# Experts in pairs in the mixture-of-experts stage: one selection gathers for two experts, and the second expert's first gate/up stands before the first's last down projection

## The chip, the cores and the metric

One core of a Trainium2 chip runs the whole kernel. The metric is the device time in microseconds of one execution of it; lower is better. The profile is of one execution more, taken by the hardware profiler.

## What is computed

The reference is a trunk of two residual layers over 256 tokens of width 1024 (a mixing block with a state-space branch and a stick-breaking attention branch, a cross attention, a feed-forward block) and a last RMSNorm, all in float32. The change touches the feed-forward block of layer 1 alone, where each token goes to two of eight experts:

```python
def swiglu(u, w_gate, w_up, w_down):
    return (jax.nn.silu(u @ w_gate) * (u @ w_up)) @ w_down

def moe_ffn(u, w_router, w_gate, w_up, w_down):
    logits = (u @ w_router).astype(jnp.float32)
    top_val, top_idx = lax.top_k(logits, TOP_K)
    top_w = jax.nn.softmax(top_val, axis=-1)
    combine = jnp.sum(jax.nn.one_hot(top_idx, N_EXPERTS, dtype=jnp.float32) * top_w[..., None],
                      axis=-2).astype(u.dtype)
    out = jnp.zeros_like(u)
    for e in range(N_EXPERTS):
        out = out + combine[..., e:e + 1] * swiglu(u, w_gate[e], w_up[e], w_down[e])
    return out
```

The inner width of an expert is 2816.

## The kernel before

**Splitting.** Every float32 operand is held as two float32r parts, `hi` (a rounded copy) and `lo` (the rest), and a product is three matmuls, hi·hi + lo·hi + hi·lo (`three`, lines 1330 to 1332). Weights come from HBM in units of 128x2048 (1 MB). SP loads them (line 330 in the expert stage, 337 at its end) into a ring of `RAW_E` = 7 slots, each load as soon as VectorE has finished the unit seven before. ScalarE copies a unit to `whi` (`split_e`, line 793), VectorE subtracts to make `wlo` (line 1278), and TensorE uses both; `whi` and `wlo` have `HL` = 3 slots, so ScalarE may write unit u only when TensorE has used unit u - 3 (`unit_used`).

**A visit.** The expert stage is a hardware loop over `n_visits`; a visit is one expert with up to 128 of its tokens, and there is a second round over the experts if any has more than 128. In the profiled execution there are 8 visits. For a visit VectorE builds `sel`, a 0/1 matrix of token by slot (`select`, line 1196, 128x128 for each of the two token tiles). TensorE multiplies the tokens (`mt_hi`, `mt_lo`) by it (`gather`, lines 1740 and 1741: 8 feature blocks x 2 token tiles x hi and lo = 32 matmuls of 128 columns), into PSUM banks 6 and 7. `gathered` (ScalarE line 769, VectorE line 1249) splits the two banks into `ue_hi` and `ue_lo`, which lie in the memory of `o_hi` and `o_lo` and have those names in the profile.

The inner width goes in `CH` = 11 chunks of 256. A chunk has three units: two for gate and up (`gate_up_e`, 12 matmuls each, tokens stationary, 512 moving columns) and one for down (`down_e`, 12 matmuls of 512 columns into banks 4 and 5, summed over all chunks of the expert). Between them come SiLU (ScalarE line 810), the product with up (`act_f`, VectorE line 1288, written to `sbw`), its transposition (`turn_e`, TensorE line 1772) and the split of that into `hT_hi` and `hT_lo` (lines 820 and 1301).

**The order by hand.** `steps(i, c)` writes TensorE's order: first half of gate/up of the next chunk, transposition of this one, second half of gate/up, down of this one. At the end of a visit there is no next chunk: `gather_next` gathers for the next visit ahead of the last two downs, and the last down is followed by the next visit's gate/up. The result of a visit is scaled and split by `y_half` (ScalarE line 775, VectorE line 1257, once the last down is through), then scattered back with the transposed selection (`scatter`, lines 1748 and 1749) in four pieces during the first chunk of the next visit: two before `steps(0, 0)`, two as `scatter_rest` inside it. VectorE adds each piece to `h` (`add_y`, line 1264). After the adds, `slots_of_this` transposes `sel` (line 1806) and picks the routing weights of the slots (line 1809), which ScalarE copies out (lines 804 and 806). VectorE then may overwrite `sel` for the next visit; it does so in chunk 2. ScalarE, VectorE and SP each have an order of their own that goes with this, every engine is strictly in order, and they meet only at semaphores. Line 797 is a one-element SiLU at the top of a visit that draws the activation table load. When the loop is over, the last result is scattered, two pieces and two more (wait on `e_add`), and the last RMSNorm follows.

Of the kernel before, what the change touches and what calls it, by code (L numbers as in the profile page):

```python
# [33 lines left out]
P = 128  # L34
# [21 lines left out]
PASS = NE * EU  # L56
AHEAD = 3
# [52 lines left out]
NNORM = 5  # L110


def trunk(nc, x, mem, units, w_dt, w_router, gains, convw, rows, ffn_row, final_row, out):
    ctx = ExitStack()
    with ctx:
# [35 lines left out]
        o_lo = sb("o_lo", [P, 4, S], F32R)  # L151

        h = sb("h", [P, NT, D])
        xn = sb("xn", [P, NT, D])
        xc = sb("xc", [P, CT, S])
# [6 lines left out]
        sel = sb("sel", [P, NT, P], F32R, over="gb")  # L162
# [32 lines left out]
        rank2 = sb("rank2", [P, NT, 2 * NE + 1])  # L195
        mask2 = sb("mask2", [P, NT, 2 * NE + 1])
# [32 lines left out]
        ue_hi = o_hi[:, :, :].rearrange("p a (b c) -> p (a b) c", c=P)  # L229
        ue_lo = o_lo[:, :, :].rearrange("p a (b c) -> p (a b) c", c=P)  # L230
# [87 lines left out]
        def _(sp):  # L318
# [53 lines left out]
            n_visits = sp.value_load(visits_i[0:1, 0:1], min_val=NE, max_val=2 * NE)  # L372
            with sp.If(n_visits > NE):
# [91 lines left out]
        def _(act):  # L465
# [300 lines left out]
            def gathered(count, r):  # L766

                act.wait_ge(ue_ps, count)
                act.activation(ue_hi[:, 4 * r:4 * r + 4, :], ps[:, 6 + r, :].rearrange("p (a b) -> p a b", a=4),
                               ACT.Copy).then_inc(ue_hi_out, 1)  # L770
# [8 lines left out]
            n_visits = act.value_load(visits_i[0:1, 0:1], min_val=NE, max_val=2 * NE)  # L779
# [4 lines left out]
            with act.Fori(0, n_visits) as n:  # L784
                slots = [act.snap((n * EU + (RAW + s)) % RAW_E) for s in range(RAW_E)]

                def split_e(j):
                    act.wait_ge(landed[(MOE0 + j) % NSEM], n * (16 * EU // NSEM) + 16 * ((MOE0 + j) // NSEM + 1))
                    act.wait_ge(unit_used, n * EU + (MOE0 + j - HL + 1))
# [5 lines left out]


                act.activation(silu_one[:, :], one[:, 0:1], ACT.Silu)
                for c in range(CH):
                    if c:
                        split_e(3 * c + 2)  # L800
                    if c == 1:

                        act.wait_ge(selT_ps, n + 1)
                        act.activation(selT[:, :], ps[:, 6, 0:S], ACT.Copy).then_inc(selT_out, 1)
                        act.wait_ge(w_ps, n + 1)
                        act.activation(wslot[:, :], ps[:, 7, 0:1], ACT.Copy).then_inc(w_out_s, 1)
                    act.wait_ge(unit_used, n * EU + (MOE0 + up_unit(c) + 1))
                    if c >= 2:
                        act.wait_ge(e_act, n * CH + (c - 1))
# [9 lines left out]
                    act.wait_ge(e_turn, n * CH + (c + 1))  # L819
# [4 lines left out]
                split_e(EU)  # L824
                split_e(EU + 1)
                y_half(n * EU + (MOE0 + EU))
                split_e(EU + 2)

            i = DEPTH * NNORM
            for t in range(NT):  # L830
                act.wait_ge(e_add, n_visits * 4 + (2 * t + 3))
# [5 lines left out]
        def _(dve):  # L837
# [398 lines left out]
            select(slice(0, 1))  # L1236
            dve.wait_ge(r_count, 1)
            link(dve.tensor_reduce(visits[:, 0:1], ps[:, 5, 0:NE], AX.X, ALU.max))
            link(dve.tensor_scalar(visits[:, 1:2], visits[:, 0:1], 128.5, float(NE), ALU.is_gt, ALU.mult))
            link(dve.tensor_scalar(visits[:, 2:3], visits[:, 1:2], float(NE), None, ALU.add))  # L1240
# [5 lines left out]
            def gathered(count, r):  # L1246

                dve.wait_ge(ue_hi_out, count)
                dve.tensor_tensor(out=ue_lo[:, 4 * r:4 * r + 4, :],  # L1249
                                  in0=ps[:, 6 + r, :].rearrange("p (a b) -> p a b", a=4),  # L1250
                                  in1=ue_hi[:, 4 * r:4 * r + 4, :].bitcast(F32),
# [16 lines left out]
            n_visits = dve.value_load(visits_i[0:1, 0:1], min_val=NE, max_val=2 * NE)  # L1268
            for r in range(2):
                gathered(r + 1, r)  # L1270
            y_half(1)
            feed(MOE0 + AHEAD - 1)
            with dve.Fori(0, n_visits) as n:
                slots = [dve.snap((n * EU + (RAW + s)) % RAW_E) for s in range(RAW_E)]

                def split_e(j):
                    dve.wait_ge(hi_made, n * EU + (MOE0 + j + 1))
# [4 lines left out]
                for c in range(CH):  # L1282
                    if c:
                        split_e(3 * c + 2)
                    dve.wait_ge(e_silu, n * CH + (c + 1))
                    if c >= 2:
                        dve.wait_ge(e_turn, n * CH + (c - 1))
                    dve.tensor_tensor(out=act_f[:, c % 2, :], in0=sg[:, c % 2, :], in1=ps[:, c % 2, 256:512],
                                      op=ALU.mult).then_inc(e_act, 1)
                    if c == 0:  # L1290
                        add_y(n * 4 + 1, 0)
                        add_y(n * 4 + 2, 1)
                    if 3 * c + 3 < EU:
                        split_e(3 * c + 3)
                    if c and 3 * c + 4 < EU:
                        split_e(3 * c + 4)
                    if c == CH - 1:
                        for r in range(2):
                            gathered(2 * n + (r + 3), r)
                    dve.wait_ge(e_hi, n * CH + (c + 1))  # L1300
# [10 lines left out]
                split_e(EU)  # L1311
                split_e(EU + 1)
                y_half(n + 2)
                split_e(EU + 2)
            for i in range(4):
                add_y(n_visits * 4 + (i + 1), i)
# [10 lines left out]
        def _(pe):  # L1327
# [404 lines left out]
            def gather(selected):  # L1732

                pe.wait_ge(sel_made, selected)
                for r in range(2):
# [17 lines left out]
            gather(2)  # L1753
            pe.wait_ge(r_done, 1)
            n_visits = pe.value_load(visits_i[0:1, 0:1], min_val=NE, max_val=2 * NE)
            with pe.Fori(0, n_visits) as n:
                def gate_up_e(chunk, unit, j, par, which, wait_bank):
# [171 lines left out]
```

## Time and profile before

| | us |
|---|---|
| runs of the kernel before | 1629.25, 1632.27, 3285.4 (median 1632.27) |
| the profiled execution, its own time | 1629.45 |
| its span in the profile | 1627.4 |
| TensorE (PE) busy | 1579.0 (97%) |
| VectorE (DVE) busy | 1218.8 (75%) |
| ScalarE (ACT) busy | 1024.1 (63%) |
| DMA, mean over the span | 250 GB/s |

The span runs from the first instruction to the last; the execution's own time lies 2.05 us above it. Matmuls are pipelined: one of 512 columns has a duration of about 0.39 us in the records but the next starts 0.23 us after it, so costs on TensorE are read from starts, not from durations. "PEld" is TensorE's loading of the stationary operand. The expert stage lies from about 805 to 1620 us.

### The profile page before, as it was taken

The numbers are of one execution on the slowest core, as the hardware profiler recorded it, in microseconds if no ns is written. First come the engines' busy times: TensorE is split into PE (matmuls) and PEld (weight loads), VectorE is DVE, ScalarE is ACT, GpSimd is POOL, SyncE is SP. The second block draws the span as 40 slices with busy tenths as digits, with TensorE's granted clock in tenths as the row PEclk, the third lists the DMA queues.
The fourth block names the chain that finished last, engine by engine and source line by source line (L and its number), as shares of the span: only waits on it lengthen the run. The fifth ranks groups of instructions, "written<-read, shape, count | busy, mean of one in ns | idle before, by whom it ended". The sixth has DMA issues, their size and how long they took to land.

```text
span 1627.4 us, 24929 instructions
## 1 busy us (share of the span) xinstructions
PE 1579.0 (97%) x9234; PEld 1380.3 (85%) x9234; DVE 1218.8 (75%) x1098; ACT 1024.1 (63%) x1023; POOL 87.7 (5%) x84
## 2 busy tenths in 40 slices
PE   7999999999998999999699999999999999999997
PEld 6899999899998899999588888888888888888885
DVE  4596765555445596765688898988989889898887
ACT  5773645544445673645367777777777777777775
POOL 2112100000000121100200000000000000000000
PEclk9999999999999999999799999999999999999998
DMA  6334553354554335553389899997999989899893
GB/s 253 122 129 182 177 197 139 136 203 179 183 180 152 108 130 181 181 181 130 128 315 376 307 366 346 353 371 307 363 352 345 374 310 373 326 363 371 299 377 137
DMA packets 57224, 406.92 MB, mean 250 GB/s; under 512 B 6848, under 2 KB 6976, under 8 KB 8272
## 3 DMA queue, kind: packets, MB, share of 16 engines
q1 hardware_dynamic: 56304, 402.92, 65.8%
q0 software_dynamic: 864, 3.21, 0.6%
q8 instruction: 40, 0.66, 0.2%
q14 instruction: 16, 0.13, 0.0%
HBM read 405.06 MB, written 1.05 MB: 250 GB/s over the span
## 4 chain that ended last, share of the span: by engine, by line
PE 87%; DVE 6%; ACT 4%; issue 1%; DMA 0%; POOL 0%; SPq 0%; DVEq 0%; ACTq 0%; POOLq 0%
PE ps L1330 27%; PE ps L1332 26%; PE ps L1331 26%; DVE wlo L1278 2%; DVE wlo L844 1%; PE ps L1741 1%; PE ps L1772 1%; ACT whi L793 1%; PE ps L1740 1%; PE ps L1541 1%; PE ps L1397 1%; DVE h L1264 1%; ACT whi L474 0%; DMA raw<-units 0%; PE ps L1457 0%
## 5 line engine op out<-in xcount | busy, mean ns | idle before, releaser
L1278 DVE TENSOR_TENSOR wlo<-raw_e,whi 128x2048 fp32r<-128x2048 f32 x264 | 604.4, 2292 | 73.7 <-ACT whi L793 64.0
L793 ACT ACTIVATE whi<-raw_e 128x2048 fp32r x264 | 505.1, 1916 | 50.9 <-PE ps L1332 50.9
L844 DVE TENSOR_TENSOR wlo<-raw,whi 128x2048 fp32r<-128x2048 f32 x115 | 273.5, 2385 | 133.0 <-ACT whi L474 132.8
L1330 PE MATMUL ps<-whi,o_hi 128*128 128x512 f32 x736 | 296.4, 403 | 3.5 <-DVE o_lo L1249 1.6
L474 ACT ACTIVATE whi<-raw 128x2048 fp32r<-128x2048 f32 x115 | 219.9, 1916 | 112.4 <-PE ps L1332 110.6
L1332 PE MATMUL ps<-wlo,o_hi 128*128 128x512 f32 x736 | 288.8, 392 | 0.0
L1331 PE MATMUL ps<-whi,o_lo 128*128 128x512 f32 x736 | 287.7, 391 | 0.0
L1330 PE MATMUL ps<-u_hi,whi 128*128 128x256 f32 x960 | 274.5, 286 | 1.3 <-DVE wlo L844 1.0
L1331 PE MATMUL ps<-u_hi,wlo 128*128 128x256 f32 x960 | 271.8, 283 | 0.0
L1332 PE MATMUL ps<-u_lo,whi 128*128 128x256 f32 x960 | 271.7, 283 | 0.0
L1330 PEld LDWEIGHTS ps<-u_hi,whi 128*128 128x128 f32 x960 | 184.2, 192 | 7.5 <-issue 4.1
L1331 PEld LDWEIGHTS ps<-u_hi,wlo 128*128 128x128 f32 x960 | 184.2, 192 | 0.4
L1332 PEld LDWEIGHTS ps<-u_lo,whi 128*128 128x128 f32 x960 | 184.2, 192 | 0.0
L1330 PE MATMUL ps<-whi,hT_hi 128*128 128x512 f32 x440 | 173.1, 393 | 1.2 <-DVE wlo L1278 0.5
L1331 PE MATMUL ps<-whi,hT_lo 128*128 128x512 f32 x440 | 171.4, 390 | 0.0
L1332 PE MATMUL ps<-wlo,hT_hi 128*128 128x512 f32 x440 | 171.3, 389 | 0.0
L1330 PEld LDWEIGHTS ps<-whi,o_hi 128*128 128x128 f32 x736 | 138.8, 189 | 34.3 <-DVE wlo L1278 4.3
L1332 PEld LDWEIGHTS ps<-wlo,o_hi 128*128 128x128 f32 x736 | 138.7, 188 | 30.6
L1331 PEld LDWEIGHTS ps<-whi,o_lo 128*128 128x128 f32 x736 | 139.1, 189 | 27.0
L1330 PEld LDWEIGHTS ps<-whi,hT_hi 128*128 128x128 f32 x440 | 82.6, 188 | 18.3 <-DVE wlo L1278 1.9
L1332 PEld LDWEIGHTS ps<-wlo,hT_hi 128*128 128x128 f32 x440 | 82.6, 188 | 17.6
L1331 PEld LDWEIGHTS ps<-whi,hT_lo 128*128 128x128 f32 x440 | 82.7, 188 | 16.3
(283 smaller groups left out, 2028.2 us busy)
## 6 DMA issues: line engine op xcount, KB each, us to landing
raw_e<-units SPq DMA_DIRECT2D x267, 1024.0 KB, 5.1
raw<-units SPq DMA_DIRECT2D x115, 1024.0 KB, 4.8
xtok<-mem POOLq DMA_DIRECT2D x2, 1024.0 KB, 5.5
h<-x SPq DMA_DIRECT2D x2, 512.0 KB, 4.5
out<-xn SPq DMA_DIRECT2D x2, 512.0 KB, 2.6
xc<-ffn_row POOLq DMA_DIRECT2D x1, 512.0 KB, 4.4
xc<-final_row POOLq DMA_DIRECT2D x1, 512.0 KB, 4.9
wdt<-w_dt SPq DMA_DIRECT2D x1, 64.0 KB, 5.5
```

The source lines that it names most:

```text
L474: act.activation(whi[:, u % HL, :], raw_at(u), ACT.Copy).then_inc(hi_made, 1)
L793: act.activation(whi[:, (MOE0 + j) % HL, :], raw_e[:, bass.ds(slots[j % RAW_E], 1), :], ACT.Copy).then_inc(hi_made, 1)
L844: dve.tensor_tensor(out=wlo[:, u % HL, :], in0=raw_at(u), in1=whi[:, u % HL, :].bitcast(F32), op=ALU.subtract).then_inc(lo_made, 1)
L1264: dve.tensor_tensor(out=h[:, i // 2, c], in0=h[:, i // 2, c], in1=ps[:, 6 + i % 2, :], op=ALU.add).then_inc(e_add, 1)
L1278: dve.tensor_tensor(out=wlo[:, (MOE0 + j) % HL, :], in0=raw_e[:, bass.ds(slots[j % RAW_E], 1), :], in1=whi[:, (MOE0 + j) % HL, :].bitcast( ...
L1330: pe.matmul(o, a_hi, b_hi, start=start, stop=False)
L1331: pe.matmul(o, a_lo, b_hi, start=False, stop=False)
L1332: return pe.matmul(o, a_hi, b_lo, start=False, stop=stop)
L1397: ins = pe.transpose(ps[:, 2 + r, S * k + P * t:S * k + P * t + P], xn[:, t, P * f:P * f + P], ident[:, :])
L1541: ins = pe.matmul(ps[:, 6 + a // 8, HD * (a % 8):HD * (a % 8) + HD], decay[:, a, :], xdt[:, c, HD * a:HD * a + HD], start=True, stop=True)
L1740: pe.matmul(o, mt_hi[:, t, f:f + P], sel[:, t, :], start=(t == 0), stop=False)
L1741: ins = pe.matmul(o, mt_lo[:, t, f:f + P], sel[:, t, :], start=False, stop=(t == 1))
```

## The change

Two experts make one run of 22 chunks. The loop is over `n_pairs` (4 in place of 8 visits). `sel` holds two selections side by side, and a gather matmul has 256 moving columns, 128 slots of each of the pair's experts. A gather writes four banks in two halves: for the first pair banks 2, 3, 6 and 7, inside the loop banks 6 and 7 twice: the first half ahead of the transposition of chunk 21, the second half between the last two downs, after the first half was read out. `ue_hi` moves into the memory of `xn`, and `ue_lo` takes that of both `o_hi` and `o_lo`. The units in HBM are put in the new order. In the middle of a pair, the second expert's first gate/up (chunk 11) stands before the first one's last down (chunk 10); `y_half`, the scatters, the adds and `slots_of` of the first expert follow in chunks 11 to 13, and the select for the next pair (now four instructions) moves to chunk 14.

```diff
+CH2 = 2 * CH
+EU2 = 2 * EU
+PAIR_Y = 3 * CH + 2
+FIRST_BANKS = (2, 3, 6, 7)
+NEXT_BANKS = (6, 7, 6, 7)
...
-            for r in range(2):
-                gathered(r + 1, r)
+            for b in range(4):
+                gathered(b + 1, b, FIRST_BANKS[b])
             y_half(MOE0)
...
-                for c in range(CH):
+                for c in range(CH2):
                     if c:
                         split_e(3 * c + 2)
                     if c == 1:
+                        slots_out(m * 2 + 1)
+                    if c == CH + 2:
+                        slots_out(m * 2 + 2)
...
                     act.activation(sg[:, c % 2, :], ps[:, c % 2, 0:256], ACT.Silu).then_inc(e_silu, 1)
-                    if 3 * c + 3 < EU:
+                    if 3 * c + 3 < EU2:
                         split_e(3 * c + 3)
-                    if c and 3 * c + 4 < EU:
+                    if c == CH:
+                        y_half(m * EU2 + (MOE0 + PAIR_Y))
+                    if c and 3 * c + 4 < EU2:
                         split_e(3 * c + 4)
-                    if c == CH - 1:
-                        for r in range(2):
-                            gathered(2 * n + (r + 3), r)
+                    if c == CH2 - 1:
+                        for b in range(2):
+                            gathered(m * 4 + (b + 5), b, 6 + b)
...
-                split_e(EU)
-                split_e(EU + 1)
-                y_half(n * EU + (MOE0 + EU))
-                split_e(EU + 2)
+                split_e(EU2)
+                for b in range(2, 4):
+                    gathered(m * 4 + (b + 5), b, 4 + b)
+                split_e(EU2 + 1)
+                y_half(m * EU2 + (MOE0 + EU2))
+                split_e(EU2 + 2)
...
             def select(column):
                 for t in range(NT):
-                    dve.tensor_scalar(sel[:, t, :], iota[:, :], rank2[:, t, column],
-                                      mask2[:, t, column], ALU.is_equal, ALU.mult).then_inc(sel_made, 1)
+                    for v in range(2):
+                        c = column(v)
+                        dve.tensor_scalar(sel[:, t, v, :], iota[:, :], rank2[:, t, c],
+                                          mask2[:, t, c], ALU.is_equal, ALU.mult).then_inc(sel_made, 1)
...
                     if c:
                         split_e(3 * c + 2)
+                    if c == CH + 1:
+                        add_y(m * 8 + 5, 0)
+                        add_y(m * 8 + 6, 1)
...
+                    if c in (0, CH + 1):
+                        add_y(m * 8 + (3 if c == 0 else 7), 2)
+                        add_y(m * 8 + (4 if c == 0 else 8), 3)
                     if c == 0:
-                        add_y(n * 4 + 3, 2)
-                        add_y(n * 4 + 4, 3)
                         split_e(4)
-                    if c == 2:
-                        dve.wait_ge(w_ps, n + 1)
-                        select(bass.ds(n + 1, 1))
+                    if c == CH + 3:
+                        dve.wait_ge(w_ps, m * 2 + 2)
+                        select(lambda v: bass.ds(m * 2 + (v + 2), 1))
...
-            def gather(selected):
-                pe.wait_ge(sel_made, selected)
-                for r in range(2):
-                    for k in range(4):
-                        f = P * (4 * r + k)
-                        o = ps[:, 6 + r, P * k:P * k + P]
+            def gather(half, banks):
+                for b in (2 * half, 2 * half + 1):
+                    for k in range(2):
+                        f = P * (2 * b + k)
+                        o = ps[:, banks[b], 2 * P * k:2 * P * k + 2 * P]
                         for t in range(NT):
-                            pe.matmul(o, mt_hi[:, t, f:f + P], sel[:, t, :], start=(t == 0), stop=False)
-                            ins = pe.matmul(o, mt_lo[:, t, f:f + P], sel[:, t, :], start=False, stop=(t == 1))
+                            pe.matmul(o, mt_hi[:, t, f:f + P], sel[:, t, :, :], start=(t == 0), stop=False)
+                            ins = pe.matmul(o, mt_lo[:, t, f:f + P], sel[:, t, :, :], start=False, stop=(t == 1))
                     ins.then_inc(ue_ps, 1)
...
                 def gather_next():
-                    pe.wait_ge(selT_out, n + 1)
-                    pe.wait_ge(w_out_s, n + 1)
-                    gather(2 * n + 4)
-                    turn_e(CH - 1, 0)
+                    pe.wait_ge(selT_out, m * 2 + 2)
+                    pe.wait_ge(w_out_s, m * 2 + 2)
+                    pe.wait_ge(sel_made, m * (2 * NT) + 4 * NT)
+                    gather(0, NEXT_BANKS)
+                    turn_e(CH2 - 1, 1)
...
+                pe.wait_ge(ue_lo_out, m * 4 + 2)
+                gate_up_e(0, MOE0, 0, 0, 0, 0, False)
+                pe.wait_ge(ue_lo_out, m * 4 + 4)
+                gate_up_e(0, MOE0 + 1, 1, 0, 1, 0, False)
+                scatter_first(0)
+                steps(0, 0, 0, before_up=lambda: scatter_rest(0), before_down=lambda: slots_of(0), first=True, start=True)
+                steps(0, 1, 0)
+                with pe.Fori(1, CH // 2) as i:
+                    steps(i, 0, 0)
+                    steps(i, 1, 0)
+                steps(CH // 2, 0, 1, stop=True)
+                steps(CH // 2, 1, 1, before_down=lambda: scatter_first(1), start=True)
+                steps(CH // 2 + 1, 0, 1, before_up=lambda: scatter_rest(1), before_down=lambda: slots_of(1))
+                steps(CH // 2 + 1, 1, 1)
+                with pe.Fori(CH // 2 + 2, CH - 1) as i:
+                    steps(i, 0, 1)
+                    steps(i, 1, 1)
+                steps(CH - 1, 0, 1, before_down=gather_next)
+                pe.wait_ge(ue_lo_out, m * 4 + 6)
+                gather(1, NEXT_BANKS)
+                down_e(CH2 - 1, MOE0 + EU2 - 1, 2, 1, False, True)
```

## Rows read from the trace of the kernel before

**Rows 1.** The chain that ended last, shares of the span by engine.
```profile
PE 87%; DVE 6%; ACT 4%; issue 1%; DMA 0%; POOL 0%; SPq 0%; DVEq 0%; ACTq 0%; POOLq 0%
```

**Rows 2.** Stretches: length, busy PE, PEld, DVE, ACT, POOL, PEclk, DMA share, GB/s.
```profile
1009.20:1108.80 99.60, 99.35 (x467) 82.03 (x467) 88.27 (x64) 73.59 (x62) 0.00 (x0) 1.00 0.92 353
...
1032.00:1100.00 68.00, 68.00 (x308) 55.85 (x308) 61.21 (x43) 50.73 (x41) 0.00 (x0) 1.00 0.98 379
```

**Rows 3.** Timeline (start, duration, engine, line), TensorE: the same point, eight chunks apart.
```profile
1034.91 0.48 PE L1330 MATMUL ps<-whi,o_hi 128*128 128x512 f32 x1
...
1102.38 0.48 PE L1330 MATMUL ps<-whi,o_hi 128*128 128x512 f32 x1
```

**Rows 4.** Timeline, TensorE: first matmul of a gather, and the transposition behind it.
```profile
1005.73 0.22 PE L1740 MATMUL ps<-sel,m_hi 128*128 128x128 f32 x1
...
1009.25 0.40 PE L1772 MATMUL ps<-ident,sbw 128*128 128x128 f32 x2
```

**Rows 5.** Timeline, TensorE, layer 0: 6 of 512 columns, 47 of 256; two slow ones.
```profile
665.28 0.39 PE L1330 MATMUL ps<-whi,u_hi 128*128 128x512 f32 x1
...
666.64 0.28 PE L1330 MATMUL ps<-o_hi,whi 128*128 128x256 f32 x1
...
672.27 0.28 PE L1332 MATMUL ps<-o_lo,whi 128*128 128x256 f32 x1
...
792.78 0.42 PE L1332 MATMUL ps<-u_lo,wr_hi 128*8 128x256 f32 x1
793.00 0.42 PE L1330 MATMUL ps<-u_hi,wr_hi 128*8 128x256 f32 x1
```

**Rows 6.** Timeline, VectorE and ScalarE beside the gather of Rows 4.
```profile
1007.61 0.41 DVE L1288 TENSOR_TENSOR sbw<-sbw,ps 128x256 f32<-128x256 f32 x1
1007.66 0.60 ACT L769 ACTIVATE o_hi<-ps 128x512 fp32r<-128x512 f32 x1 [1.35 <-PE ps L1741]
...
1008.29 0.69 DVE L1249 TENSOR_TENSOR o_lo<-ps,o_hi 128x512 fp32r<-128x512 f32 x1 [0.27 <-ACT o_hi L769]
```

**Rows 7.** Timeline: a weight split, and TensorE around the end of the scatters.
```profile
1023.11 2.29 DVE L1278 TENSOR_TENSOR wlo<-raw_e,whi 128x2048 fp32r<-128x2048 f32 x1 [0.47 <-ACT whi L793]
...
1024.96 0.40 PE L1749 MATMUL ps<-u_lo,selT 128*128 128x512 f32 x1
1025.45 0.49 PE L1330 MATMUL ps<-whi,o_hi 128*128 128x512 f32 x1
```

**Rows 8.** Timeline, VectorE: the last two adds of a visit, and its select.
```profile
1025.65 1.28 DVE L1264 TENSOR_TENSOR h<-h,ps 128x512 f32<-128x512 f32 x2
...
1045.27 0.59 DVE L1196 TENSOR_SCALAR sel<-iota,rank,mask 128x128 fp32r<-128x128 f32 x2
```

**Rows 9.** Into the stage: VectorE's first select, TensorE's first unit, stretches as in Rows 2.
```profile
804.30 0.60 DVE L1196 TENSOR_SCALAR sel<-iota,rank,mask 128x128 fp32r<-128x128 f32 x2
...
813.70 0.79 PE L1330 MATMUL ps<-whi,o_hi 128*128 128x512 f32 x1 [1.60 <-DVE o_lo L1249]
...
805.00:809.00 4.00, 3.96 (x19) 3.99 (x19) 2.84 (x5) 0.27 (x1) 0.00 (x0) 0.50 1.02 428
...
818.00:820.00 2.00, 2.00 (x8) 1.56 (x8) 0.00 (x0) 0.00 (x0) 0.00 (x0) 0.83 0.81 262
```

**Rows 10.** Out of the stage: VectorE's split of the last result, TensorE's first scatter.
```profile
1613.79 1.28 DVE L1257 SCALAR_TENSOR_TENSOR u_lo<-ps,wslot,u_hi 128x1024 fp32r<-128x1024 f32 x1
...
1615.34 0.49 PE L1748 MATMUL ps<-u_hi,selT 128*128 128x512 f32 x1 [3.12 <-DVE u_lo L1257]
```

**Rows 11.** ScalarE at the top of a visit: table load, and first SiLU.
```profile
1018.11 1.28 ACT L797 ACT_TABLE_LOAD   x1
...
1020.61 0.38 ACT L810 ACTIVATE sbw<-ps 128x256 f32<-128x256 f32 x1 [1.00 <-PE ps L1332]
```

**Rows 12.** DMA: SP's waits from 909 to 1609; queues and issues from 1100 to 1600.
```profile
SPq L330 <- DVE wlo L1278: 516.3, 224, 6.1
...
q14 instruction: 1, 0.01, 0.0%
...
raw_e<-units SPq DMA_DIRECT2D x164, 1024.0 KB, 5.0
```

More of the change, by code:

```diff
@@ L1267, in _ @@
             dve.wait_ge(r_done, 1)
[L1268 to L1270 removed]
+            n_pairs = dve.value_load(visits_i[0:1, 0:1], min_val=NE // 2, max_val=NE)
+            for b in range(4):
+                gathered(b + 1, b, FIRST_BANKS[b])
             y_half(1)
             feed(MOE0 + AHEAD - 1)
[L1273 to L1274 removed]
+            with dve.Fori(0, n_pairs) as m:
+                slots = [dve.snap((m * EU2 + (RAW + s)) % RAW_E) for s in range(RAW_E)]
                 def split_e(j):
[L1277 removed]
+                    dve.wait_ge(hi_made, m * EU2 + (MOE0 + j + 1))
                     dve.tensor_tensor(out=wlo[:, (MOE0 + j) % HL, :], in0=raw_e[:, bass.ds(slots[j % RAW_E], 1), :],
@@ L1752, in _, with gate_up_e @@
             pe.wait_ge(ut_lo, NT)
-            gather(2)
+            pe.wait_ge(sel_made, 2 * NT)
+            gather(0, FIRST_BANKS)
+            gather(1, FIRST_BANKS)
             pe.wait_ge(r_done, 1)
-            n_visits = pe.value_load(visits_i[0:1, 0:1], min_val=NE, max_val=2 * NE)
-            with pe.Fori(0, n_visits) as n:
-                def gate_up_e(chunk, unit, j, par, which, wait_bank):
-                    pe.wait_ge(lo_made, n * EU + (unit + 1))
+            n_pairs = pe.value_load(visits_i[0:1, 0:1], min_val=NE // 2, max_val=NE)
+            with pe.Fori(0, n_pairs) as m:
+                def gate_up_e(chunk, unit, j, par, half, expert, wait_bank):
+                    pe.wait_ge(lo_made, m * EU2 + (unit + 1))
                     if wait_bank:
-                        pe.wait_ge(e_act, n * CH + (chunk - 1))
+                        pe.wait_ge(e_act, m * CH2 + (chunk - 1))
                     for k in range(4):
-                        a = 4 * which + k
-                        ins = three(ps[:, par, :], ue_hi[:, a, :], ue_lo[:, a, :],
+                        a = 4 * half + k
+                        ins = three(ps[:, par, :], ue_hi[:, a, expert, :], ue_lo[:, a, expert, :],
                                     w(whi, MOE0 + j, k, 0, 512, 512), w(wlo, MOE0 + j, k, 0, 512, 512),
@@ L1769, in turn_e @@
                 def turn_e(chunk, par):
[L1770 removed]
+                    pe.wait_ge(e_act, m * CH2 + (chunk + 1))
                     for f in range(2):
@@ L1783, in down_e, with steps @@
                     ins.then_inc(unit_used, 1)
-                    return ins
-                def steps(i, c, before_up=None, before_down=None, start=False):
-                    gate_up_e(i * 2 + (c + 1), i * 6 + (MOE0 + 3 * c + 2), 2, (c + 1) % 2, 0, not start or c)
+                def steps(i, c, expert, before_up=None, before_down=None, first=False, start=False, stop=False):
+                    gate_up_e(i * 2 + (c + 1), i * 6 + (MOE0 + 3 * c + 2), 2, (c + 1) % 2, 0, expert, not first)
                     turn_e(i * 2 + c, c)
@@ L1877, in ffn_units, with pair_units, both @@
         return out + [dn[CH - 1]]
-    def expert_units(g, u, d):
-        def both(c, half):
+    def pair_units(g, u, d, experts):
+        def both(e, c, half):
             r = (512 * half, 512 * half + 512)
-            two = np.stack([blocks(m, r, 256 * c, 256, 1024).reshape(P, 4, 256) for m in (g, u)], 2)
+            two = np.stack([blocks(m[e], r, 256 * c, 256, 1024).reshape(P, 4, 256) for m in (g, u)], 2)
             return two.reshape(P, UNIT)
-        dn = [blocks(d, (256 * c, 256 * c + 256), 0, D) for c in range(CH)]
-        out = [both(0, 0), both(0, 1)]
-        for c in range(CH - 1):
-            out += [both(c + 1, 0), both(c + 1, 1), dn[c]]
-        return out + [dn[CH - 1]]
+        chunks = [(e, c) for e in experts for c in range(CH)]
+        dn = [blocks(d[e], (256 * c, 256 * c + 256), 0, D) for e, c in chunks]
+        out = [both(*chunks[0], 0), both(*chunks[0], 1)]
+        for i, (e, c) in enumerate(chunks[1:]):
+            out += [both(e, c, 0), both(e, c, 1), dn[i]]
+        return out + [dn[-1]]
     out = [mix_unit(0, *m) for m in MIX] + ffn_units(i["ffn_w_gate"][0], i["ffn_w_up"][0], i["ffn_w_down"][0])
     out += [mix_unit(1, *m) for m in MIX]
-    for e in range(NE):
-        out += expert_units(i["moe_w_gate"][0, e], i["moe_w_up"][0, e], i["moe_w_down"][0, e])
+    for e in range(0, NE, 2):
+        out += pair_units(i["moe_w_gate"][0], i["moe_w_up"][0], i["moe_w_down"][0], (e, e + 1))
     assert len(out) == NUNITS
```

150 lines of the change are left out of this document (73 added, 77 removed).

## The prediction

> **What bounds the kernel now.** I read the chain of waits first: 87% of the path that ended last is TensorE [rows 1]. Then the stretches: in one visit of 99.6 us TensorE is busy 99.35, at the full clock (granted 1.00, 2.4 GHz), VectorE 88.3 and ScalarE 73.6 [rows 2]. The reader is to see that TensorE has no idle time that a reordering could take back; what counts is how many matmul starts a visit has, and how often VectorE, at 89%, is a moment late.
>
> So I cost TensorE by starts. Six matmuls of 512 columns take 666.64 - 665.28 = 1.36 us, 0.227 each [rows 5]. Eight chunks take 1102.38 - 1034.91 = 67.47 us, 8.43 each [rows 3]; 36 x 0.227 = 8.17 is matmuls and 0.27 the transposition with what it costs the next start. A gather of 32 matmuls of 128 columns takes 1009.25 - 1005.73 = 3.52 us, 0.110 each [rows 4]. A visit is thus 11 x 8.43 + 3.52 + 8 scatters x 0.227 (1.8) + about 1.0 for the slots + 0.3 for one late weight split = 99.4, which agrees with the stretch. The late split: after the last scatter of a visit the next matmul starts 1025.45 - 1024.96 = 0.49 us later in place of 0.23, because VectorE's split began at 1023.11 and took 2.29 [rows 7]. That is 0.26 us a visit.
>
> DMA: in the middle of a visit the share is 0.98 at 379 GB/s [rows 2]. It is still no bound: SP waited 516 us of 700 for VectorE to free a slot, and a unit lands 5.0 us after its issue [rows 12], while seven slots are about 20 us of work.
>
> **The change, part by part.**
>
> *The wide gather.* In layer 0, 47 starts of float32r matmuls with 256 moving columns, each with its own 128x128 weight load as in the gather, take 672.27 - 666.64 = 5.63 us, 0.120 each [rows 5]. So twice the columns cost 9% more a matmul. A pair needs 32 x 0.120 = 3.83 us in place of 2 x 3.52 = 7.04: 3.21 saved, and four pairs run inside the loop (the last gathers for nobody, as the last visit did): **-12.8 us**. Bounds: nothing saved, if the cost went with columns (0.220 each), and -13.5 if it were no dearer than the narrow one. I take 0.120, the row of the same shape.
>
> *First gate/up ahead of the last down, in mid-pair.* No matmul goes. Before, the transposition of the last chunk already had a down between it and its use, and no stall stands there in the timeline; so by itself this is worth 0. What could be late is the PSUM turnover: down 10 ends, then ScalarE's `y_half` and VectorE's (1.28 [rows 10]) must have read banks 4 and 5 before down 11. Between the two downs stand a first half of gate/up, a transposition and a second half, 2.72 + 0.27 + 2.72 = 5.7 us, against about 0.3 + 1.0 + 0.4 + 1.3 = 3 on the readers' side. It hides. Bound: 0 to +1 us a pair if another split gets ahead of it.
>
> *The transposition of chunk 21.* Here is a new wait. Before, the whole gather (3.52 us) covered the path from gate/up through SiLU to the product on VectorE, which ran from 1007.61 to 1008.02, 2.3 us after the gather began at 1005.73 [rows 4, 6]. Now half a gather stands there, 16 x 0.120 = 1.92 us, so TensorE is ready at +1.92 and can go at about +2.43: **+0.5 us a pair, +2.0 in all**. Behind it in TensorE's queue are down 20 and the second half of the gather; nobody else waits for it except ScalarE's `hT_hi`, which has 2.7 us of down 20 to hide in. The second half waits for the two evictions of the first: ScalarE 0.60, VectorE 0.69 each [rows 6], done about 3.8 us after the gather began, against 5.4 for its turn. Hidden. Bounds 0 to +1 a pair.
>
> *Adds and slots of the first expert.* At chunk 12 VectorE has to do, in order: split 38, two adds, product, split 39, split 40, `hT_lo`, two adds (0.64 each [rows 8]), and `slots_of` on TensorE waits for the last. Before, the unit 4 split came behind the adds; now split 40 stands ahead. Walked with 2.25 us a split, 0.35 a small one and 0.64 an add, VectorE is done 24.7 us after the chunk that ends with down 10 began, and TensorE arrives at 24.5: +0.3 us a pair, **+1.2**; behind it waits down 12. Bounds 0 to +2 a pair; VectorE's slack is all that hides it.
>
> *Select of four.* Two cost 0.59 us [rows 8] and no stall followed. Four cost 1.2; the next split then comes 0.6 later than in an undisturbed chunk, where it is 0.6 to 0.7 early: +0.1 a pair, **+0.4**.
>
> *The turn of the pair.* ScalarE now does two evictions between the splits of units 66 and 67, VectorE also. My walk has unit 67's split ready when TensorE wants it, and units 68 and 69 late by 0 to 0.15: the late split of 0.26 stays once a pair at about 0.2, and goes once (the mid-pair walk has 1 us of slack for unit 39). 4 x 0.2 - 8 x 0.26 = **-1.3**. One table load (1.28 us, with 1.00 idle behind it [rows 11]) a pair instead of two: off the path, 0.
>
> *Into the stage.* VectorE makes four selections in place of two: +0.6 us [rows 9] before TensorE can begin. The gather runs at granted clock 0.50 (1.2 GHz) [rows 9], and there a matmul of 256 columns starts every 0.213 us [rows 5], as a narrow one did (6.87 us / 32), so it takes 6.8 us either way and ends near 812.5. Before, TensorE then stood 1.60 us for VectorE's second split and began its first unit at 813.70 [rows 9]. Now the first half is split while the second is gathered, and the unit begins at 812.5: **-1.2**. Bounds -4 (below) to +0.6.
>
> *Out of the stage.* The last `y_half` of VectorE began at 1613.79 and TensorE's first scatter at 1615.34, 3.12 us idle [rows 10]. Now two evictions (0.60 each on ScalarE) push the split ahead of `y_half` back by about 0.9: **+0.9**.
>
> SP and POOL issue the same transfers in the same places; only the order of the units in HBM changes.
>
> Sum: -12.8 + 2.0 + 1.2 + 0.4 - 1.3 - 1.2 + 0.9 = -10.8 us against the profiled execution of 1629.45 (span 1627.4 and 2.05 around it): 1618.7. The undisturbed runs shown are 1629.25 and 1632.27, middle 1630.8, or 1.3 above that execution; I put the median at **1620**. The median shown, 1632.27, is the middle of three with one far out.
>
> **Rivals.**
>
> *The clock comes up earlier.* In 805 to 809 TensorE was busy 3.96 of 4.00 us and stayed at 0.50; it reached full in 818 to 820, some 5 us after the first dense unit began at 813.70 [rows 9]. If the wide gather counts as the units did, the rise comes at about 810.5: the rest of the gather at 0.120 and both units at 0.227 end near 817.3, where my forecast has 820.3: 3 us less, **1617**. Against: the narrow gather, just as busy, lifted nothing. 12%.
> The Trainium skill, "TensorE: Matmul & The Clock Gate", Part 1, says that the half rate is the default and sustained activity releases it; by that alone the gather at 805 should already have done so, and the trace does not agree.
>
> *VectorE falls behind further than walked.* Each boundary has 0 to 0.7 us of slack in my walk, from rounded numbers. If each of the eight comes out 0.7 late: +5.6, **1625.5**. For: a split late already. Against: the extra work on TensorE roughly pays for VectorE's. 15%.
>
> *Instructions must be fetched again at each turn of the loop; this is the case on the slower side.* ScalarE's and VectorE's loop bodies double (ScalarE from about 62 to 124 busy instructions). Between 1100 and 1600 us only one instruction packet was moved, so the present bodies stay on the chip [rows 12]. If the doubled ones do not, the branch back stands for a transfer at three turns. ScalarE has 1.0 us of idle there [rows 11]; the first SiLU, its product and the next split, already just in time, are behind it. With a landing of 5.0 us [rows 12], 3 x 4.0 = 12 us: the gain is gone, **1632**; with two fetches in a row or a queue ahead of them 3 x 9, 1647. It decides from 10.8 / 3 + 1.0 = 4.6 us a fetch on. 6%.
> The Trainium skill, "Runtime: NRT & Kernel Launch", Instruction fetch mechanics, states this rule: a taken branch whose target lies outside the two blocks held forces a fetch by DMA. One packet in 500 us over five back branches shows that this trace has no such miss; for the longer body no run here can tell yet.
>
> *The wide gather is no cheaper*, that is, the columns cost 0.220 in 256-column form too. Then only the stalls are left: 1620 + 12.8 = **1633**. Against it 47 rows at 0.120. 3%.
>
> **How the numbers follow.** Forecast (1616.5 to 1623 with its own bounds) 62%, clock 12%, VectorE 15%, fetch 6%, no cheaper 3%, something else 2%. The range reaches down to 1614 (clock, and no new stall) and up to 1629 (VectorE late at every boundary by 1 us). A measurement of this kernel can tell about 2% from no change, 32 us; the gain is 0.7%. Faster by over 2% asks for 22 us more than all gathers together cost: 0.02. Slower by over 2% asks for the dearest form of the fetch case and more: 0.02. The rest, 0.96, is within.
>
> **What would show it.** Gather matmuls, 160 in place of 288, spaced 0.12 and 1.92 us a half in the loop; a pair of about 196.4 us where two visits take 199.0 (twice 99.5); a wait of TensorE before the transposition of chunk 21 of about 0.5 us, released by VectorE's product; the first unit at about 812.5; a wait of up to 0.5 before the slots in mid-pair. The forecast is wrong if a pair takes 199 or more, if instruction packets appear between the pairs, or if TensorE waits for VectorE's weight splits more than 1 us a pair.

## The result and the profile after

| | us |
|---|---|
| the kernel before, median of its runs | 1631.35 (1629.25 to 3285.4) |
| the changed kernel, median of 4 runs | 1610.29 (1608.92 to 1612.2) |
| ratio, 95% interval | 0.9875 (0.9863 to 0.9888) |
| profiled execution: own time, span | 1609.85, 1608.1 |

The change is worth 1.25%, some 20 us. That is under the 2% that I called tellable, but clear of its interval, and twice the forecast: 1610.3 lies below the range of 1614 to 1629. The span fell by 19.3 us. One run of the kernel before, 3285.4 us, is in a state far slower than the others and is left out of the ratio.

The page of the changed kernel: the chain by engine, and the issues of the weight units (KB each, median us to landing).

```profile
PE 88%; DVE 5%; ACT 4%; issue 2%; DMA 0%; POOL 0%; SPq 0%; DVEq 0%; ACTq 0%; POOLq 0%
...
raw_e<-units SPq DMA_DIRECT2D x267, 1024.0 KB, 6.1
```

TensorE is the path as before [rows 1]. DMA was no bound before [rows 12], and still is none: SP waited 429 us of the 592 from 1000 to 1592 for VectorE to free a slot.

I cut the time at three points, all starts of TensorE's matmuls: the first scatter (the entry ends), the start of the last down's last matmul (1611.83 and 1592.40), and the end.

| us | before | after | difference |
|---|---|---|---|
| span's start to first scatter | 821.62 | 816.99 | -4.6 |
| first scatter to last down's last start | 790.2 | 775.4 | -14.8 |
| from there to the end | 15.6 | 15.7 | +0.1 |
| span | 1627.4 | 1608.1 | -19.3 |

**The entry.** Stretches of the changed kernel (length, busy PE, PEld, DVE, ACT, POOL, granted clock, DMA share, GB/s) and three starts: first gather matmul, first unit, first scatter.

```profile
805.00:809.00 4.00, 3.14 (x15) 3.07 (x16) 3.86 (x10) 0.60 (x1) 0.00 (x0) 0.50 1.01 426
809.00:811.50 2.50, 2.50 (x21) 2.50 (x21) 1.54 (x4) 1.20 (x2) 0.00 (x0) 0.92 1.02 423
```
```profile
806.24 0.55 PE L1765 MATMUL ps<-sel,m_hi 128*128 128x256 f32 x1 [0.86 <-DVE sel L1214]
...
811.53 0.40 PE L1356 MATMUL ps<-whi,xn_r 128*128 128x512 f32 x1
...
816.99 0.39 PE L1773 MATMUL ps<-u_hi,selT 128*128 128x512 f32 x1
```

Against [rows 9]: the gather begins 1.2 us later, 0.5 of it for the four selections and the rest from ahead of the stage, yet the first unit comes 2.2 us earlier and the first scatter 4.6. The granted clock is 0.92 on average in 809 to 811.5, that is, it went from 0.50 to 1.00 inside the gather, some 3 us after its first matmul; before, it rose five microseconds into the units. The first unit starts without a wait, at 0.23 us a matmul.

**The loop.** The same transposition (chunk 0) of two pairs, and the pair's end: the first gather half, the transposition of chunk 21, VectorE's product.

```profile
1015.91 0.38 PE L1799 MATMUL ps<-ident,sbw 128*128 128x128 f32 x2
...
1211.18 0.38 PE L1799 MATMUL ps<-ident,sbw 128*128 128x128 f32 x2
```
```profile
996.78 0.28 PE L1765 MATMUL ps<-sel,m_hi 128*128 128x256 f32 x1
...
999.13 0.44 PE L1799 MATMUL ps<-ident,sbw 128*128 128x128 f32 x2 [0.28 <-DVE sbw L1309]
```
```profile
998.66 0.41 DVE L1309 TENSOR_TENSOR sbw<-sbw,ps 128x256 f32<-128x256 f32 x1
```

A pair takes 195.27 us; two visits took 199.0. The half gather is 16 x 0.120 = 1.92 us, so the transposition could have started at 998.70; it started at 999.13, 0.43 late, behind a product that began at 998.66. This new wait is as forecast.

Now the two restarts of a pair. At the top of a pair, where no down stands ahead of the new expert's units:

```profile
1212.09 0.40 PE L1774 MATMUL ps<-u_lo,selT 128*128 128x512 f32 x1
1212.59 0.50 PE L1356 MATMUL ps<-whi,xn_r 128*128 128x512 f32 x1
...
1215.69 0.50 PE L1843 MATMUL ps<-comb,sel 128*128 x4
1216.34 0.50 PE L1356 MATMUL ps<-whi,hT_hi 128*128 128x512 f32 x1
```

and in mid-pair, where one does:

```profile
1121.05 0.40 PE L1774 MATMUL ps<-u_lo,selT 128*128 128x512 f32 x1
1121.29 0.39 PE L1356 MATMUL ps<-whi,xn_r 128*128 128x512 f32 x1
...
1124.24 0.50 PE L1843 MATMUL ps<-comb,sel 128*128 x4
1124.61 0.48 PE L1356 MATMUL ps<-whi,hT_hi 128*128 128x512 f32 x1
```

At the top the matmul after the scatters comes 0.50 after the one before it, and the one after the slots 0.65; in mid-pair 0.24 and 0.37. Each is 0.27 to 0.28 us of waiting for a weight split, and in mid-pair both are gone. The views of the waits say the same: weight loads of TensorE that waited for VectorE's splits (us in total, times, longest), before and after:

```profile
PEld ps L1330 <- DVE wlo L1278: 6.2, 16, 0.6
```
```profile
PEld ps L1356 <- DVE wlo L1296: 3.1, 8, 0.6
```

Sixteen times is two for each of 8 visits. I had taken one of them [rows 7] as all there was. The other stands behind the slots, in the kernel before 0.66 us from the last start to the next, where it is 0.37 in mid-pair now:

```profile
1128.04 0.50 PE L1809 MATMUL ps<-comb,sel 128*128 x4
1128.70 0.50 PE L1330 MATMUL ps<-whi,hT_hi 128*128 128x512 f32 x1 [0.16 <-DVE wlo L1278]
```

**Fetches at the turn of the loop.** From 1000 to 1580 us, three turns of the doubled loop, the queues moved

```profile
q1 hardware_dynamic: 28107, 204.57, 93.0%
q14 instruction: 1, 0.01, 0.0%
```

one instruction packet, as many as before [rows 12]. Three turns of the doubled bodies brought no fetch at each turn, and that rival is out.
The Trainium skill ("Runtime: NRT & Kernel Launch", Instruction fetch mechanics) says that a branch out of the blocks held forces a fetch; this row shows no fetch that goes with the turns.

### The profile page after: what moved, and what is told of

Same layout as the page of the kernel before. It is cut to its first block, busy times and chain, and to the rows that moved or that the text cites. A ratio compares the mean times of both kernels' runs of the same rounds, so it can differ in the third digit from the quotient of the medians.

```text
span 1608.1 us, 24591 instructions
## 1 busy us (share of the span) xinstructions
PE 1561.5 (97%) x9106; PEld 1365.2 (85%) x9106; DVE 1217.4 (76%) x1102; ACT 1019.2 (63%) x1017; POOL 87.8 (5%) x84
## 3 DMA queue, kind: packets, MB, share of 16 engines
q0 software_dynamic: 864, 3.21, 0.6%
## 4 chain that ended last, share of the span: by engine, by line
PE 88%; DVE 5%; ACT 4%; issue 2%; DMA 0%; POOL 0%; SPq 0%; DVEq 0%; ACTq 0%; POOLq 0%
PE ps L1356 27%; PE ps L1358 27%; PE ps L1357 27%; PE ps L1799 1%; DVE wlo L1296 1%; ACT whi L802 1%; DVE wlo L860 1%; PE ps L1567 1%; PE ps L1423 1%; ACT whi L482 1%; DMA raw<-units 0%; PE ps L1765 0%; PE ps L1766 0%; PE ps L1483 0%; DVE h L1282 0%
## 5 line engine op out<-in xcount | busy, mean ns | idle before, releaser
L1356 PE MATMUL ps<-whi,xn_r 128*128 128x512 f32 x704 | 281.5, 400 | 0.5
L1358 PE MATMUL ps<-wlo,xn_r 128*128 128x512 f32 x704 | 275.3, 391 | 0.0
L1357 PE MATMUL ps<-whi,o_both 128*128 128x512 f32 x704 | 274.4, 390 | 0.0
L1358 PEld LDWEIGHTS ps<-wlo,xn_r 128*128 128x128 f32 x704 | 132.1, 188 | 28.3
L1356 PEld LDWEIGHTS ps<-whi,xn_r 128*128 128x128 f32 x704 | 132.2, 188 | 27.1 <-DVE wlo L1296 2.2
L1357 PEld LDWEIGHTS ps<-whi,o_both 128*128 128x128 f32 x704 | 132.5, 188 | 25.2
```

The lines of the kernel that those rows point to most:

```text
L1356: pe.matmul(o, a_hi, b_hi, start=start, stop=False)
L1357: pe.matmul(o, a_lo, b_hi, start=False, stop=False)
L1358: return pe.matmul(o, a_hi, b_lo, start=False, stop=stop)
```

## The experiments

Four kernels on one chip came first; there the kernel before had 1630.65 us.

**The first gather alone, in the wide form.** The kernel before, with

```diff
-            gather(2)
+            gather_first()      # two = sel[:, t, :].unsqueeze(1).to_broadcast([P, 2, P]), banks 2, 3, 6, 7
```

> The kernel before, but its first gather alone in the wide form: 32 matmuls of 256 columns (the 128 selected slots twice, the second copy unused) into banks 2, 3, 6, 7, each bank split as soon as it is there; the loop is the one of before. Theory A (the wide form lifts TensorE's clock, and the first unit finds its operands split): the granted clock reaches 1.00 by about 811, and the first scatter, at 821.6 us before, comes near 817; the time falls by 4 to 5 us (ratio about 0.997). Rival (the early clock of the changed kernel was the chance position of its start): the clock stays at 0.50 to about 818, and only the 1.6 us wait of the first unit and its consequences go, 1 to 1.5 us (0.999).

Measured: 1626.47 us, ratio 0.9977 (0.9967 to 0.9986).

```profile
805.67 0.55 PE L1749 MATMUL ps<-sel,m_hi 128*128 128x256 f32 x1 [0.34 <-DVE sel L1200]
...
812.50 0.49 PE L1338 MATMUL ps<-whi,o_hi 128*128 128x512 f32 x1 [1.12 <-DVE o_lo L1275]
...
818.08 0.39 PE L1769 MATMUL ps<-u_hi,selT 128*128 128x512 f32 x1
```
```profile
809.00:812.00 3.00, 2.38 (x18) 2.17 (x17) 1.02 (x3) 1.35 (x4) 0.00 (x0) 0.93 1.00 412
```

The clock is 0.93 in 809 to 812 and the first scatter comes at 818.1 in place of 821.6. The first unit waits 1.12 us for the last of four splits, which the changed kernel doesn't, since there the first unit needs only two banks. The visits stay at 99.5 us. So without any change of the loop the wide gather brings the early clock, and the first gather as a whole about 4 us. Of the 3.5 us in the profile, 2.3 are the units at the full clock (5.58 us from the first unit to the first scatter in place of 7.92) and 1.2 the earlier first unit. In that 1.2 the faster end of the gather and the four banks, each split as soon as it is there, come together; the run doesn't part them.

**The first gather alone, in the narrow form.** The changed kernel, with

```diff
-            gather(0, FIRST_BANKS)
-            gather(1, FIRST_BANKS)
+            gather(0, FIRST_BANKS, wide=False)      # 64 matmuls of 128 columns, sel[:, t, v, :]
+            gather(1, FIRST_BANKS, wide=False)
```

> The changed kernel, but its first gather in the narrow form: 64 matmuls of 128 columns for the pair; the loop is unchanged. Theory A (the narrow form does not lift the clock, however long it goes on): all 64 start 0.213 us apart, 13.7 us, the clock rises about 5 us into the first units; the first scatter comes some 10 us later than in the changed kernel (7 for the gather, up to 3 for the units), time +8 to +11 us. Rival (duration of the activity alone counts): the clock rises about 5 to 8 us into the gather and the loss is 3 us or less.

Measured: 1621.31 us, ratio 0.9943 (0.9926 to 0.9959), 9.6 us over the changed kernel's 1611.72 of this chip.

```profile
812.00:815.00 3.00, 3.00 (x16) 3.00 (x15) 0.63 (x1) 0.28 (x1) 0.00 (x0) 0.50 1.02 426
...
821.00:824.00 3.00, 3.00 (x10) 2.42 (x10) 1.51 (x2) 2.45 (x3) 0.00 (x0) 0.50 0.03 14
824.00:827.00 3.00, 3.00 (x14) 2.49 (x13) 2.48 (x2) 2.44 (x3) 0.00 (x0) 0.95 0.00 0
```

```profile
807.62 0.45 PE L1767 MATMUL ps<-sel,m_hi 128*128 128x128 f32 x1 [0.85 <-DVE sel L1214]
...
821.31 0.73 PE L1356 MATMUL ps<-whi,xn_r 128*128 128x512 f32 x1
```

The narrow gather runs from 807.62 to 821.31, 13.7 us, TensorE busy without a break and at 0.50 throughout; the clock rises only in 824 to 827, some 3 us into the units, where I had expected 5. So it isn't for want of time that the clock stayed low in the kernel before. Why one form is followed by the rise and the other not, these runs don't show.

**The gathers in the loop, in the narrow form.** The changed kernel, with

```diff
-                    gather(0, NEXT_BANKS)
+                    gather(0, NEXT_BANKS, wide=False)
...
-                gather(1, NEXT_BANKS)
+                gather(1, NEXT_BANKS, wide=False)
```

> The changed kernel, but the gathers inside the loop in the narrow form, 64 matmuls of 128 columns per pair, in the same two halves. If the wide form saves (0.220 - 0.120) x 32 = 3.2 us a pair, and the wait before the transposition of chunk 21 (0.44 us in the changed kernel) goes because half a narrow gather takes 3.5 us, a pair takes 195.27 + 3.2 - 0.4 = 198.0 us, in all +11 us (1621). If the gain of the loop came from the mid-pair order alone, a pair stays at 195.3.

Measured: 1622.47 us, ratio 0.995 (0.9933 to 0.9966).

```profile
1020.24 0.38 PE L1801 MATMUL ps<-ident,sbw 128*128 128x128 f32 x2
...
1218.35 0.38 PE L1801 MATMUL ps<-ident,sbw 128*128 128x128 f32 x2
```

A pair takes 198.11 us, 2.84 more than with the wide form: 3.21 for the columns, less the wait that the longer half covers. It is still 0.9 us shorter than two visits (199.0), with the same matmuls: that is the order's part, the two late splits (0.55), and the pace of the chunks (about 0.35 a pair, see the last section).

**The changed kernel again.**

> The changed kernel as it is, on the chip of these runs, to set the other three against and to see how steady the entry is. Theory A: first scatter within 1 us of 817, pair period 195.27. Rival (chance position): the clock rises at another point of the entry, so that the first scatter moves by 2 us or more.

Measured: 1611.72 us, ratio 0.9878 (0.9862 to 0.9895). Pair 195.28.

```profile
807.63 0.55 PE L1765 MATMUL ps<-sel,m_hi 128*128 128x256 f32 x1 [0.86 <-DVE sel L1214]
...
819.70 0.39 PE L1773 MATMUL ps<-u_hi,selT 128*128 128x512 f32 x1
```
```profile
812.00:815.00 3.00, 3.00 (x18) 2.87 (x17) 1.38 (x2) 1.18 (x4) 0.00 (x0) 0.70 0.99 412
```

The first scatter came at 819.70, 2.7 us later than in the first profile. By its own words theory A missed here (within 1 us of 817), and the rival's sign (2 us or more) came. 1.4 of the 2.7 is only that the gather began later; from the gather's start the scatter comes after 12.1 us, where it was 10.8, so 1.3 is the clock. It was 0.50 up to 812 and 0.70 on average in 812 to 815: the rise came some 6.2 us after the first wide matmul, near the gather's end, where it is 3.0 to 3.7 us in the first profile and the two other runs so far with a wide first gather. So the point of the rise does vary from one execution to the next. That the form plays no part doesn't follow: even 6.2 us is less than half of the 13.7 that the narrow gather ran without a rise.

Four more on another chip, with the kernel before at 1630.46 us.

**The old order in mid-pair.** The changed kernel, with

```diff
-                steps(CH // 2, 0, 1, stop=True)
+                turn_e(CH - 1, 0)
+                down_e(CH - 1, MOE0 + EU - 1, 2, 0, False, True)
+                gate_up_e(CH, MOE0 + EU, 0, 1, 0, 1, True)
+                gate_up_e(CH, MOE0 + EU + 1, 1, 1, 1, 1, False)
```

and ScalarE, VectorE and the units to match.

> The changed kernel with one part undone: in mid-pair the first expert's last down stands again ahead of the second expert's first gate/up (transposition 10, down 10, both halves of gate/up 11, then on as in the changed kernel; the units in HBM, ScalarE and VectorE in the order that goes with it). Theory (the order is worth something by itself, since at such a restart the weight splits and hT have no down in front of them as cover): down 10 waits about 1.2 us for hT, the first half of gate/up 11 about 1 us for its split, and a pair takes 2.3 to 3.2 us more, 197.6 to 198.5; time +9 to +13 us. Rival, my prediction's term (the order is worth 0): a pair stays at 195.3 to 195.6.

Measured: 1627.62 us, ratio 0.9984 (0.9974 to 0.9993), 15.4 us over the changed kernel of this chip (1612.26). Three waits of TensorE at each mid-pair:

```profile
1106.47 0.47 PE L1360 MATMUL ps<-whi,hT_hi 128*128 128x512 f32 x1 [1.02 <-DVE hT_lo L1324]
1110.12 0.49 PE L1360 MATMUL ps<-whi,xn_r 128*128 128x512 f32 x1 [0.65 <-DVE wlo L1298]
...
1120.46 0.50 PE L1360 MATMUL ps<-whi,xn_r 128*128 128x512 f32 x1 [1.58 <-DVE wlo L1298]
```

A pair takes 199.34 us, 4.1 more, where I had expected 2.3 to 3.2. I had counted the first two waits and missed the third: SiLU of chunk 11 needs both halves of gate/up, ScalarE makes it before the next split, and with no down between them TensorE is back before VectorE is through. Without the new order almost all of the gain would be lost: where no gather stands ahead of the last down, the order is worth 4 us a pair, with ScalarE's and VectorE's splits placed as in this run (another placing was not tried). Before, the old order cost only the two late splits; that the gather was the cover there is read from its place in front of the last down, not tested by itself.

**The transposition of chunk 21 behind down 20.** The changed kernel, with

```diff
                     gather(0, NEXT_BANKS)
-                    turn_e(CH2 - 1, 1)
...
+                turn_e(CH2 - 1, 1)
                 pe.wait_ge(ue_lo_out, m * 4 + 6)
                 gather(1, NEXT_BANKS)
```

and `split_e(EU2)` of ScalarE ahead of `hT_hi` there.

> The changed kernel, with the transposition of chunk 21 moved from in front of down 20 to behind it, so that half a gather (1.92 us) and a down (2.72) stand between the second expert's last gate/up and it; ScalarE then splits unit 66 ahead of hT_hi of that chunk. If the 0.44 us wait on VectorE's product is all that stands there, it goes: a pair takes 194.8 us in place of 195.3, the time falls by 1.8 us (ratio to the kernel before about 0.9867 where the changed one has 0.988). Rival: the wait only moves to down 21 (its transposed product has the second half gather, 1.92 us, as cover) or to the split of unit 66 or 67, and the pair stays at 195.3.

Measured: 1607.99 us (1607.78 to 1609.0), ratio 0.9863 (0.9846 to 0.9879).

```profile
1015.56 0.38 PE L1799 MATMUL ps<-ident,sbw 128*128 128x128 f32 x2
...
1210.37 0.38 PE L1799 MATMUL ps<-ident,sbw 128*128 128x128 f32 x2
```

A pair takes 194.81 us, 0.46 less; the wait is gone and nothing took its place. By the profile that is 1.8 us; the medians differ by 4.3. Between the two profiled executions the rest is the entry (first scatter at 817.14, in the changed kernel of this chip at 819.05) and the pace of the chunks, neither of which the edit touches. This version has the best time of those that compute everything, though its interval overlaps that of the changed kernel.

**Short adds.** The changed kernel, leaving out 504 of 512 columns of the last two adds at a pair's top:

```diff
-                        add_y(m * 8 + (3 if c == 0 else 7), 2)
+                        add_y(m * 8 + (3 if c == 0 else 7), 2, 8 if c == 0 else 512)      # and the same for 3
```

> The changed kernel with work left out: at the top of a pair the last two of the four adds to h take 8 columns in place of 512 (waits and signals are kept), some 1 us less for VectorE per pair. Theory (at a restart the late split before down 0, 0.29 us, is VectorE's load, and the one before the second half of gate/up 1, 0.27 us, is the chain SiLU, ScalarE's split, VectorE's split): the first goes, the second stays, a pair takes 195.0 us in place of 195.3. Rival (both hang on ScalarE's splits): nothing changes.

Measured: 1611.68 us, ratio 0.9888 (0.9871 to 0.9904), the first pair 195.26. Both late splits stay, 0.28 each. My theory falls in this form; the rival holds so far.

**The changed kernel, third time.**

> The changed kernel as it is, on the chip of these runs, to set the other three against. Pair period 195.27 to 195.30 us; the first scatter 10.7 to 12.1 us after the first gather's start, as in the two looks so far, if the clock rises 3 to 6 us into the wide gather.

Measured: 1612.26 us, ratio 0.9884 (0.9868 to 0.9901). First scatter 10.65 us after the gather's start, at the lower edge of what I expected; the clock rose 2.9 us into the gather. But the pair takes 195.64, not 195.28.

```profile
1018.32 0.38 PE L1799 MATMUL ps<-ident,sbw 128*128 128x128 f32 x2
...
1213.96 0.38 PE L1799 MATMUL ps<-ident,sbw 128*128 128x128 f32 x2
```

Its waits are the same; the undisturbed chunks in most of it take 8.43 us, where the first profile had 8.42. That is told of in the last section.

Two more, with the kernel before at 1630.24 us.

**Unit 4's split ahead of hT_hi.** The kernel with the transposition of chunk 21 behind down 20, with

```diff
+                    if c == 0:
+                        split_e(4)
                     act.wait_ge(e_turn, m * CH2 + (c + 1))
                     act.activation(hT_hi[:, c % 2, 0, :], ps[:, 2 + c % 2, 0:256], ACT.Copy).then_inc(e_hi, 1)
-                    if c == 0:
-                        split_e(4)
```

> The kernel of e5 (late transposition) with one more edit: at the top of a pair ScalarE splits unit 4 ahead of hT_hi of chunk 0 in place of behind it, some 1.2 us earlier. The short adds changed nothing, so ScalarE's split is one cause of the 0.28 us wait before down 0. Theory (two chains of the same length end there, ScalarE's split 4 and VectorE's four adds ahead of its split 4): taking ScalarE's away alone changes nothing either, the pair stays at 194.8 us. Rival (ScalarE alone): the wait goes, 194.5.

Measured: 1609.1 us, ratio 0.9871 (0.9855 to 0.9888). The waits for splits are still eight, 3.1 us, as in the kernel that it starts from; the pair reads 195.11, 0.3 over that kernel, with chunks of 8.43 us in place of 8.42, which over 22 chunks is 0.35.

**Both chains shorter.** The last kernel, again leaving out 504 of 512 columns of those two adds.

> The kernel of e9 with work left out as in the run of short adds: the last two of the four adds at the top of a pair take 8 columns in place of 512. Both chains are now shorter. Theory (two chains of the same length): the wait before down 0 goes and the one before the second half of gate/up 1 (0.28) stays; a pair takes 194.5 us. Rival (neither is the cause; the wait is in TensorE itself, as after the float32 matmuls of the slots): 194.8.

Measured: 1607.47 us, ratio 0.9856 (0.9839 to 0.9872), a pair 194.48. The view of the waits, of the kernel before this one and of this one:

```profile
PEld ps L1356 <- DVE wlo L1296: 3.1, 8, 0.6
```
```profile
PEld ps L1356 <- DVE wlo L1296: 2.2, 4, 0.6
```

Four of the eight are gone, one a pair. So two chains of nearly the same length end at down 0 of a pair, ScalarE's (hT_hi, then split 4) and VectorE's (adds, then split 4): shortening either one alone did nothing. VectorE's alone was shortened in the kernel with the early transposition of chunk 21, the other two in the one with the late; the waits at the top of a pair are the same in both, eight and 3.1 us.

## Why the prediction was wrong

It forecast 10.8 us of gain, and 20 were measured. By its own steps:

*The wide gather: right.* -12.8 us; the 16 matmuls of a half take 1.91 us in the profile, and the narrow form in the loop cost 2.84 a pair net of the wait, 11.4 in all.

*The transposition of chunk 21: right.* +0.5 a pair forecast, 0.43 read, and moving it took 0.46 away.

*First gate/up ahead of the last down, "by itself this is worth 0": wrong, and the step with the wrong reasoning.* I looked for a stall of `hT` at the old visit's end and found none, and didn't ask what the new expert's units wait for when no down stands ahead of them. The order puts 2.7 us of matmuls between the new expert's gate/up and its next split's user. In place of 0, it removes the two late splits in mid-pair, 0.55 us a pair, 2.2 in all (with narrow gathers in the loop a pair was still 0.9 shorter than two visits, 0.55 of it this); with the gather gone from there, its absence costs 4.1 a pair. Tied to it is the count: the trace of before had two late splits a visit, and I took one, and booked the other 0.3 as part of the slots.

*Adds and slots +1.2, select +0.4: wrong by a small sum.* Neither wait is in the profile. My walk had VectorE 0.2 us late at the slots, added up over 24.7 us from rounded durations; in the profile its adds end at 1123.5, 0.5 us before the slots start (1124.02).

*The turn of the pair, -1.3:* I had eight late splits in the kernel before and left four; there were sixteen and eight stay. These last three items and the order's 0 made +0.3 in my sum; the runs give -2.2.

*Into the stage, -1.2: wrong in size, and the term that missed by most.* It is -4.6. The mechanism is the one that I had written down as the first rival, with 12%: the clock comes up inside the wide gather. Its first scatter was put near 817.3 and came at 816.99, and that it is so near is in part luck: the gather began 0.6 us later than I had put it (806.24 for 805.6), and the clock rose about 1.1 us earlier (809.4 for 810.5). What misled me was reading the narrow gather's 7 us at 0.50 as evidence on any gather. It was evidence on the narrow form alone.

*Out of the stage, +0.9:* the wait is 3.46 in place of 3.12 [rows 10], +0.3, and the end as a whole +0.1.

Added up with what was measured: -12.8 + 1.8 - 2.2 - 4.6 + 0.1 = -17.7 of the 19.3. About 1.2 more is the pace of the chunks, which differs between the two profiled executions and isn't the change's; 0.4 is not accounted for.

The low end of the range, 1614, was the early clock and no new stall, with the order's gain at 0. Its bounds for the order were 0 to +1 us a pair, so no gain from it could enter, and the late splits were counted at half their number. (The upper end has a slip: eight boundaries late by 1 us give 1628, not 1629. Nothing hangs on it.)

## What to carry to other kernels

In a pipeline of splits and matmuls, look at what stands between the last use before a restart and the first wait after it: an order that keeps a long matmul group there can be worth much more than the stall that the trace of before shows (here 0.55 us a pair beside the old kernel, and 4.1 once the gather was gone from there). Count waits by the view of waits, not by the first one met in the timeline. Where a stage begins at the low clock, read the granted clock again for the form that the change brings: what the old form's row shows holds for the old form.

## What the hardware showed that I had not expected

- The clock. 64 narrow float32r matmuls (128 columns, 0.213 us apart, 13.7 us, no gaps, one profile) left the granted clock at 0.50, as the 32 of the kernel before had done; 32 wide ones (256 columns, also 0.213 us apart) were followed by 1.00 within 2.8 to 3.7 us of the first in nine of the ten profiles with a wide first gather, and 6.2 in the tenth. The reason is open.
The Trainium skill ("TensorE: Matmul & The Clock Gate", Part 1) says that sustained activity releases the throttle; with the wide gather the trace agrees, with the narrow one it doesn't.
- Width. At the full clock the narrow one starts every 0.110 us, the wide one every 0.120: 256 columns for 9% more than 128.
- Pace. The same undisturbed chunk of 36 matmuls and a transposition takes 8.43 us in one stretch and 8.42 in another (8.433 and 8.417 over thirty chunks), in one and the same kernel and even within one execution, at a granted clock of 1.00. Over 88 chunks that is 1.4 us, as large as some terms of the sum; single profiles can't tell an edit of that size by their span, only by the place itself.
